# The sample's part of a decoder layer moved beside the prompt's recurrent rule

### Which function is being tuned?

```python
def gdn_branch(...):                 # prompt: chunks in order, state carried; sample: one step from state_gdn
    q, k = l2_normalize(q) * dk ** -0.5, l2_normalize(k)
    o, s = gated_delta_chunked(q, k, v, g, beta, s0)      # triangular solve in each chunk, then
    # v_new = u - w @ s;  o = q_dec @ s + qk @ v_new;  s = s * g_last + k_dec.T @ v_new
    return rms_norm(o, out_gain) * silu(z), s

def dsa_attend(...):
    rel = relu(einsum('bthd,bsd->bths', iq, ik_all))
    score = einsum('bths,bth->bts', rel, iw)              # causal
    _, sel = top_k(score, 256)
    k_sel, v_sel = gather_kv(sel)                         # sample: from paged caches, through page_table
    p = softmax(q @ k_sel * d ** -0.5 + rel_bias[bucket(pos - sel)])
    return p @ v_sel

def layer(...):
    x = x + concat(gdn, dsa) @ w_out
    return x + conv_ffn(rms_norm(x))
```

### Which lines change?

The four stages for the sample become one class, `Sample`, whose work on each engine is a generator of steps with weights. The rule's stage is split in two blocks: pairs 0 to 3 of the rule run beside the sample's steps, pairs 4 to 7 beside the whole prompt attention. The rule's tiles and semaphores live across both blocks. The slot boxes are made in 8 half pages where they were 4 pages, and the sample's work shares four PSUM banks.

```diff
-                rule_and_attention(nc, K, ...)
-                delta_step(nc, K, ...)
-            with ExitStack() as step:
-                step_select(nc, K, ...)
-                step_slots(nc, K, ...)
-                step_attend(nc, K, ...)
+                heads(nc, K, ins, outs)
...
+STEP_PAIRS = 4
+def heads(nc, K, ins, outs):
+    with phase(nc, "rule") as (c_rule, stack_rule):
+        rule = Delta(c_rule, K, ...)
+        with phase(nc, "step") as (c, stack):
+            gate = Gates(c, K, ...)
+            sample = Sample(c, K, ins, outs)
+            pairs = range(0, STEP_PAIRS)
+            beside = lambda stream: Beside(stream, sample.total(), rule.total(pairs))
+            block = open_block(nc, stack, c)
...
+            @block.tensor
+            def _(pe):
+                gate.tensor(pe)
+                rule.tensor(pe, beside(sample.tensor(pe)), pairs)
...
+            @block.gpsimd
+            def _(pool):
+                gate.gpsimd(pool)
+                sample.begin(pool)
+                pool.wait_ge(gate.S["g"], 1)
+                rule.gpsimd(pool, beside(sample.gpsimd(pool)), pairs, gate.S["ready"])
...
+        with phase(nc, "att") as (c, stack):
+            att = Attention(c, K)
+            pairs = range(STEP_PAIRS, NT // 2)
+            beside = lambda stream: Beside(stream, att.total(), rule.total(pairs))
+            block = open_block(nc, stack, c)
...
+            @block.tensor
+            def _(pe):
+                rule.tensor(pe, beside(att.tensor(pe)), pairs)
...
 class Delta:
...
-    def tensor(self, pe, side):
+    def tensor(self, pe, side, pairs):
         K, S, A, B = self.K, self.S, self.A, self.B
-        for j in range(self.N // 2):
+        for j in pairs:
...
+class Sample:
+    W_PREP, W_SCORE, W_RULE, W_SEARCH, W_SLOT, W_ATTEND = 3.0, 2.6, 2.0, 2.4, 5.0, 2.4
...
+    def total(self):
+        return (2 * self.W_PREP + (self.UNITS + 2) * self.W_SCORE + self.RULE_STEPS * self.W_RULE + (self.ROUNDS + 2) * self.W_SEARCH
+                + self.SLOT_STEPS * self.W_SLOT + self.ATTEND_STEPS * self.W_ATTEND)
...
+    def tensor(self, pe):
+        yield from self.prepare_tensor(pe)
+        yield from self.score_tensor(pe)
+        yield from self.rule_tensor(pe)
+        yield from self.search_tensor(pe)
+        yield from self.slot_tensor(pe)
+        yield from self.attend_tensor(pe)
...
+    def score_tensor(self, pe):
+        K, S, bank = self.K, self.S, self.bank
+        for step in range(self.UNITS + 2):
+            u = step
+            if u < self.UNITS:
+                i = u // self.PER
+                if u % self.PER == 0:
+                    pe.wait_ge(K.s_page[i % 2], i // 2 * 16 + 16)
+                if u >= 2:
+                    pe.wait_ge(S["copy"], u - 1)
+                for k in range(4):
+                    last = pe.transpose(bank[u % 2][:, k * P:(k + 1) * P], self.pages[i % 2][:, u % self.PER * 4 + k, :], K.ident[:, :])
+                last.then_inc(S["turn"], 1)
+            u = step - 1
+            if 0 <= u < self.UNITS:
...
+                for k in range(4):
+                    last = pe.matmul(bank[2 + u % 2][:, k * 32:(k + 1) * 32], self.turned[u % 2][:, k, :],
+                                     self.bd[:, u // self.PER, :, :, :].rearrange("p k q h -> p (k q h)"), start=True, stop=True)
+                last.then_inc(S["score"], 1)
+            yield self.W_SCORE
...
+    def search_tensor(self, pe):
+        K, S, bank = self.K, self.S, self.bank
+        for m in range(self.ROUNDS):
+            pe.wait_ge(S["row"], m + 1)
+            pe.matmul(bank[0][:, 0:PAIRS], K.halves[:, :], self.row[:, :], start=True, stop=True).then_inc(S["total"], 1)
+            yield self.W_SEARCH
...
+    def search_vector(self, dve, step):
...
+        def tally(level):
+            dve.tensor_tensor(nhit[:, :], sn[:, :], level, ALU.is_ge)
+            step(dve.tensor_tensor(hit[:, :, :], s[:, :, :], level.unsqueeze(2).broadcast_to(wide), ALU.is_ge))
+            dve.tensor_reduce(row[:, :], hit[:, :, :], AX.X, ALU.add).then_inc(S["row"], 1)
...
+        for bit in range(30, -1, -1):
...
+            tally(trial[:, :].bitcast(F32))
+            yield self.W_SEARCH
+            too_few(31 - bit)
...
+        pool.wait_ge(S["slots"], 1)
+        for src, buf, sem in ((ks, self.kg, K.s_k), (vs, self.vg, K.s_v)):
+            for m in range(QUARTERS):
+                for i in range(PAIRS):
+                    pool.indirect_dma_start(buf[:, m, i, :], None, src, ...).then_inc(sem, 16)
+                yield self.W_ATTEND
```

More of the change, by code:

```diff
@@ L671, in __missing__ @@
         return self[name]
[L674 to L800, removed]
-            pe.wait_ge(E["osq"], 1)
-            pe.matmul(p_oss[:, :], K.ones[:, :], osq[:, :], start=True, stop=True).then_inc(E["oss"], 1)
-            pe.wait_ge(E["apart"], 1)
-            for i in range(R // 4):
-                if i >= 2:
-                    pe.wait_ge(s_sum, i - 1)
-                pe.matmul(p_u[i % 2][:, :, :], kt[:, :], vm[:, i * 4:(i + 1) * 4, :], start=True, stop=True).then_inc(s_upd, 1)
@@ L1016, in step_slots @@
-def step_slots(nc, K, page_table):
-    VALS = 4
-    with phase(nc, "slot") as (c, stack):
-        pid, part = c.sb("pid", [P, PAIRS], I32), c.sb("part", [P, 2, PAIRS], I32)
-        side = c.sb("side", [P, SIDE])
-        nextkey = c.sb("nextkey", [P, PAGE])
-        page = c.sb("page", [P, 1])
-        rank = c.sb("rank", [P, PAIRS, PAGE])
-        ranki, ab = c.sb("ranki", [P, PAIRS, PAGE], I32), c.sb("ab", [P, 2, PAIRS, PAGE], I32)
-        a, b_ = c.sb("a", [P, PAIRS, PAGE]), c.sb("b", [P, PAIRS, PAGE])
-        row, offset = c.sb("row", [P, PAIRS]), c.sb("offset", [P, PAIRS])
-        val = c.sb("val", [P, PAIRS, VALS - 1])
-        hot = [c.sb(f"hot{b}", [P, PAGE, SIDE], BF16) for b in range(2)]
-        left = [c.sb(f"left{b}", [P, PAGE, 2, SIDE], BF16) for b in range(2)]
-        right = [c.sb(f"right{b}", [P, PAGE, VALS, SIDE], BF16) for b in range(2)]
-        boxes = c.sb("boxes", [2 * SIDE, VALS, PAIRS, SIDE])
-        spread = c.sb("spread", [2 * SIDE, QUARTERS, P])
-        own = c.sb("own", [P, SIDE])
-        picked = c.sb("picked", [P, QUARTERS, VALS * PAIRS, SIDE])
-        got = c.sb("got", [P, QUARTERS, VALS, PAIRS])
-        at = c.sb("at", [P, QUARTERS, PAIRS])
-        p_r, p_box = c.ps("r", [P, 512]), c.ps("box", [2 * SIDE, PAIRS, P])
-        p_s = c.ps("s", [P, QUARTERS, VALS * PAIRS * SIDE])
-        S = {n: c.sem(n) for n in "pid iota cut spread step rows before boxed box boxes spreadmm".split()}
-        s_left, s_right = c.sems("left"), c.sems("right")
-        block = open_block(nc, stack, c)
-        @block.sync
-        def _(sp):
-            credit(sp, c)
-            table = page_table.rearrange("(i q) c -> q c i", q=2)
-            for req in range(2):
-                sp.dma_start(pid[req * NPAGE:(req + 1) * NPAGE, :], table[req], allow_slow_non_contiguous=True)\
-                  .then_inc(S["pid"], 16)
-            sp.wait_ge(S["pid"], 4 + 32)
-        @block.gpsimd
-        def _(pool):
-            pool.iota(side[:, :], pattern=[[1, SIDE]], base=0, channel_multiplier=0, allow_small_or_imprecise_dtypes=True)
-            pool.iota(nextkey[:, :], pattern=[[1, PAGE]], base=1, channel_multiplier=0, allow_small_or_imprecise_dtypes=True)
-            pool.iota(page[:, :], pattern=[[0, 1]], base=0, channel_multiplier=1, allow_small_or_imprecise_dtypes=True)\
-                .then_inc(S["iota"], 1)
-            pool.memset(spread[:, :, :], 1.0).then_inc(S["cut"], 1)
-            v = spread[:, :, :].rearrange("k m p -> k (m p)")
-            pool.wait_ge(S["cut"], 4 + 1)
-            pool.affine_select(out=v, in_=v, compare_op=ALU.is_ge, fill=0.0, base=0, pattern=[[1, QUARTERS * P]],
-                               channel_multiplier=-SIDE).then_inc(S["cut"], 1)
-            pool.wait_ge(S["cut"], 4 + 2)
-            pool.affine_select(out=v, in_=v, compare_op=ALU.is_ge, fill=0.0, base=SIDE - 1, pattern=[[-1, QUARTERS * P]],
-                               channel_multiplier=SIDE).then_inc(S["spread"], 1)
-        @block.tensor
-        def _(pe):
-            pe.wait_ge(S["rows"], 4 + 1)
-            pe.matmul(p_r[:, 0:PAIRS], K.page_before[:, :], row[:, :], start=True, stop=True).then_inc(S["before"], 1)
-            for i in range(PAIRS):
-                pe.wait_ge(s_left[i % 2], 4 + i // 2 + 1)
-                pe.wait_ge(s_right[i % 2], 4 + i // 2 + 1)
-                for k in range(PAGE):
-                    last = pe.matmul(p_box[:, i, 0:VALS * SIDE], left[i % 2][:, k, :, :].rearrange("p q a -> p (q a)"),
-                                     right[i % 2][:, k, :, :].rearrange("p v b -> p (v b)"), start=(k == 0), stop=(k == PAGE - 1))
-                last.then_inc(S["box"], 1)
-            pe.wait_ge(S["boxes"], 4 + 1)
-            pe.wait_ge(S["spread"], 4 + 1)
-            for m in range(QUARTERS):
```

(216 more changed lines are left out.)

1036 lines of the change are left out of this document (687 added, 349 removed).

### What does the profiler show before the change?

How to read it: one execution, slowest core, us unless ns; L and a number is a source line. 1 busy time by engine, 2 the same in 40 slices (tenths; PEclk the granted TensorE clock), 3 DMA queues, 4 the chain that set the end, 5 groups by cost and what they waited for, 6 DMA issues and landing times. The chain is left out here.

```text
span 4657.1 us, 51408 instructions
## 1 busy us (share of the span) xinstructions
PE 3985.0 (86%) x19290; PEld 3182.1 (68%) x19290; DVE 2136.5 (46%) x4206; ACT 1528.2 (33%) x2435; POOL 691.7 (15%) x547
## 2 busy tenths in 40 slices
PE   7788888888588888988859348989999999979999
PEld 4444454445287777877749334459999999958877
DVE  5538989898834433433322651224444444430200
ACT  2125565565434444544402001112222222221211
POOL 0100000000032222221200020111111111124443
PEclk9889899999768889989955557999999999989999
DMA  2242222120211111101031013311111111145433
GB/s 90 82 105 58 73 53 64 44 63 23 72 57 36 49 36 39 32 21 33 3 119 72 0 37 109 108 56 44 48 55 36 55 36 55 45 127 178 129 105 117
DMA packets 287233, 298.37 MB, mean 64 GB/s; under 512 B 33999, under 2 KB 231503, under 8 KB 282026
## 3 DMA queue, kind: packets, MB, share of 16 engines
q1 hardware_dynamic: 271822, 256.80, 19.2%
q0 software_dynamic: 2112, 20.97, 1.2%
q10 hardware_dynamic: 13120, 18.25, 1.2%
HBM read 202.16 MB, written 94.10 MB: 64 GB/s over the span
## 5 line engine op out<-in xcount | busy, mean ns | idle before, releaser
L530 PE MATMUL chan_p_g<-ht,chan_w 128*128 128x412 f32 (+1 forms) x1760 | 678.3, 529 | 62.7 <-ACT chan_flat L578 33.7
L1568 PE MATMUL up_p_g<-ht_high,up_wh 128*128 128x412 f32 (+1 forms) x1760 | 617.7, 351 | 0.3 <-POOL up_wl L1614 0.3
L1568 PE MATMUL up_p_g<-ht_high,up_wl 128*128 128x412 f32 (+1 forms) x1760 | 615.2, 350 | 0.0
L1568 PE MATMUL up_p_g<-ht_low,up_wh 128*128 128x412 f32 (+1 forms) x1760 | 615.2, 350 | 0.0
L530 PEld LDWEIGHTS chan_p_g<-ht,chan_w 128*128 128x128 f32 x1760 | 341.9, 197 | 310.5 <-issue 230.7
L1586 ACT ACTIVATE up_pre<-up_p_g 128x412 f32<-128x412 f32 (+1 forms) x220 | 113.6, 516 | 748.9 <-PE up_p_g L1568 748.9
L1948 ACT ACTIVATE chan_signed<-chan_sc,chan_trial 128x512 bf16<-128x512 f32 (+6 forms) x224 | 305.2, 1362 | 148.4 <-DVE chan_trial L2003 127.7
L1568 PEld LDWEIGHTS up_p_g<-ht_high,up_wh 128*128 128x128 f32 x1760 | 331.5, 188 | 1.9 <-issue 0.7
L1568 PEld LDWEIGHTS up_p_g<-ht_low,up_wh 128*128 128x128 f32 x1760 | 331.4, 188 | 1.2
L1568 PEld LDWEIGHTS up_p_g<-ht_high,up_wl 128*128 128x128 f32 x1760 | 331.2, 188 | 0.5
L1638 DVE TENSOR_SCALAR up_acc<-up_pre,up_taps 128x2048 f32<-128x2048 f32 x44 | 59.3, 1347 | 574.9 <-ACT up_pre L1586 574.9
(11 more groups left out here) (521 smaller groups left out, 6962.2 us busy)
## 6 DMA issues: line engine op xcount, KB each, us to landing
down_a<-scratch_act SPq DMA_DIRECT2D x88, 512.0 KB, 3.6
scratch_act<-up_acc SPq DMA_DIRECT2D x22, 1028.0 KB, 5.2
up_w<-in_w_up SPq DMA_DIRECT2D x44, 512.0 KB, 6.4
chan_iq<-scratch_iq SPq DMA_DIRECT2D x28, 512.0 KB, 7.1
scratch_qkv<-chan_acc SPq DMA_DIRECT2D x12, 1028.0 KB, 4.6
mid_raw<-scratch_qkv SPq DMA_DIRECT2D x16, 768.0 KB, 5.4
chan_w<-in_w_in SPq DMA_DIRECT2D x22, 512.0 KB, 4.4
proj_x<-in_x_prompt SPq DMA_DIRECT2D x16, 512.0 KB, 3.6
```

The lines of the kernel that those rows point to most:

```text
L530: last = pe.matmul(p_g[u % BANKS][:, 0:cols.stop - cols.start], weights[:, k, :], K.ht[:, k, cols], start=(k == 0), stop=(k == KD - 1))
L1568: last = pe.matmul(p_g[u][:, 0:cols.stop - cols.start], wp[s][:, k, :], hp[:, k, cols], start=(k == 0 and m == 0), stop=(k == KD - 1 and m ...
```

### How fast was the old version?

| what | value |
|---|---|
| time, median of 3 runs | 4660.68 us (4658.73 to 4661.22) |
| the profiled execution: its own time, its span | 4658.32 us, 4657.1 us |
| PE busy (TensorE matmuls) | 3985.0 us, 86% of the span |
| PEld busy (TensorE weight loads) | 3182.1 us, 68% |
| DVE busy (VectorE) | 2136.5 us, 46% |
| ACT busy (ScalarE) | 1528.2 us, 33% |
| POOL busy (GpSimd) | 691.7 us, 15% |
| granted TensorE clock, mean | 0.884 |

### What happened to the run time?

About level: a run takes 0.45% less time than it did.

The kernel after the change takes 4638.5 us (median of 6 runs, 4633.54 to 4646.78), the kernel before 4660.03 us: a ratio of 0.9955, with a 95% interval from 0.9943 to 0.9968. It is faster by 22 us, where 230 us were forecast.

What follows compares the result with a forecast made beforehand. TensorE was taken to bound the rule and attention stage (busy 889 of 1010 us); 1010 + 170 + 110 = 1290 us would replace 1520, 230 us less, giving 4430 us, range 4330 to 4540.

Steps and rivals of the forecast that it cites:

- the sample's 285 us of TensorE time: Sample part behind rule and attention: TensorE busy 285 of 510 us, mostly at clock 0.50; moved, estimated about 170 us.
- waits of the search, the slot boxes and the gathered keys, the denser attention and the joint of the two halves: In the merged stages: TensorE waiting between rule steps, attention in half as many pairs, and the joint; together 110 us.
- the strongest way to slower: First half: waits keep clock 0.50; 285 us kept, about 220 added, 30 of waits; kernel about 4690 us; slower 0.05.
- interleaving pays at all: Sample's 510 us stage moved into the rule and attention stage: 230 us less, chance of faster 0.93.

### Why was the prediction wrong?

The direction was right. The size was not: 22 us were gained, and the forecast was 230 us (4430 us, in a range from 4330 to 4540 us). The main cause is TensorE's clock in the new first half, where four pairs of the rule run beside the sample. It is 0.59, where the old stage of rule and attention had 0.86, and 0.50 even where TensorE never stands still (busy 80.00 of 80 us). TensorE's busy time in the changed stages rose from 1198 to 1248 us for the same 7712 matmul records. One useless matmul of 384 columns in each of the 64 score steps raised the clock of that stretch from 0.62 to 0.97 and made the kernel 65 us faster, from 4638.5 to 4573.7 us. The same matmul with 32 columns left the clock low and made it 42 us slower.

1. *That the sample's 285 us of TensorE time would become about 170 us at the rule's clock.* This step failed. The forecast had TensorE's busy time fall by 115 us; it rose by 50 us. That is 165 of the 204 us by which the change of these stages (26 us instead of 230) missed. The ratio of 0.6 from one clock to the other was sound: where a wide matmul lifted the score stretch to 0.97, the records of a score step took 1.58 us instead of 2.81. What failed is that the sample would get the rule's clock. With the sample moved behind the four pairs, these pairs alone ran at 0.62, and beside the attention the other four ran at 0.91. So the sample did not come up; the rule, parted from the attention, went down. That the attention's wide matmuls had kept the clock up fits this, but no run puts them back. A warning stood in the trace before: with the scores alone TensorE was busy 120.00 of 120 us at 0.50, so the low clock there did not come from waits that a second stream could fill.

2. *That waits of the search, the slot boxes and the gathered keys, the denser attention and the joint of the two halves would cost 110 us.* As a sum this was nearly right: TensorE's idle time fell by 76 us where 115 us were forecast, a miss of 39 us. Its parts were guessed together, so the closeness may be luck. And the search was hidden worse than thought. With 30 of 33 rounds left out the kernel took 4538.8 us, 100 us less, which is 3.3 us a round; standing alone before the change a round took 2.8 us. VectorE's count stands behind the rule's update, which waits for TensorE's product, and TensorE then waits for the count, 2.9 us in the case shown. Over the search these are 30 waits with 79.5 us in total.

3. *That the strongest way to slower was a clock of 0.50 in the first half, brought about by waiting.* It put the stages at 1545 us, and they took 1512 us, but two errors partly cancel: its busy time of 1394 us (285 + 889 + 220) was 146 us too high, its idle time of 151 us was 113 us too low. The low clock came, the reason was too narrow. In the score stretch TensorE is busy 270 of 281 us and yet at 0.62 on average. In the search, where it does wait, wide matmuls added behind the counts as well did not lift the clock above 0.63 in any 40 us, and the kernel took 4616.5 us, 43 us more than with those in the score steps alone. The Trainium skill's page "TensorE: Matmul & The Clock Gate", in "Part 1: The HAM clock gate", says that the gate is set by how busy the engine has been recently. The trace agrees in the search (busy 95 of 174 us, clock 0.51), and differs in the score stretch (busy 80.00 of 80 us, clock 0.50) if busy means what the records call busy; the measurement decides.

4. *That interleaving pays at all.* It does: with the sample run behind the four pairs the kernel took 4767.9 us, 129 us more.

With the wide matmuls in the score steps and without 30 search rounds the kernel took 4476.2 us: the two gains, 65 and 100 us, add up. They are not shares of the miss, since the wide matmuls' own 42 us are in the first, and the forecast had waits of the search in it too. What the low clock costs behind the score stretch, 484 us at 0.58, was not measured: no run raised it there for long. Open is what in the matmuls the clock answers to. A stretch of the slot boxes, 1850 to 1925 us, most of its records 16-bit matmuls of 64 columns and TensorE busy only 43 of 75 us, ran at 0.80; no run here explains that.

### What carries over to other kernels?

A stage's clock is read from its present mix of work. Before work is moved beside a part of it, ask what clock that part has without the rest: here the rule ran at 0.86 with the attention in one stage, and four of its pairs alone ran at 0.62. A chain between two engines is not hidden by steps of another stream if each of its links stands behind a link of that stream; price it at its full length, as here, where a search round cost 3.3 us beside the rule and 2.8 us alone.

### What did the runs show of the hardware that was not expected?

TensorE stayed at its lower clock, 0.50, through 80 us in which the records show it busy without a gap, on 32-bit matmuls of 32 to 128 columns; in the kernel before, with the scores alone, it did so through 120 us. A useless matmul of 384 columns in each of the 64 score steps brought their stretch from 0.62 to 0.97, so that 42 us of added work shortened it from 281 to 219 us.
